# The end of a decoder block on eight cores: the last two norms' diagonals, the order of the last sums, and five unread matmuls

**Profile.** The page is one execution under the profiler, slowest core; times in us unless marked ns, Lnnn a source line. Parts: engine busy times, 40 slices in busy tenths (PEclk is TensorE's granted clock), DMA queues, the critical chain, the costliest instruction groups (busy, mean ns, idle before and its releaser), DMA issues.

```text
span 1031.0 us, 15584 instructions; the slowest of 8 cores (1026.7 to 1031.0 us)
## 1 busy us (share of the span) xinstructions
PE 968.4 (94%) x5598; PEld 452.8 (44%) x5598; DVE 577.3 (56%) x844; ACT 387.6 (38%) x599; POOL 208.1 (20%) x282
## 2 busy tenths in 40 slices
PE   0499999999999999999999999999999999999995
PEld 0344444444444444444444444444444444444444
DVE  0346868685878787878877621244212243253654
ACT  3366545453545454545267611100111100233233
POOL 3000322232121212122564210000100001123214
PEclk9799999999999999999999999999999999999997
DMA  9980472767352535042812252200622202210222
GB/s 205 184 217 1 70 116 25 121 80 92 58 97 90 120 111 99 1 62 34 122 31 42 42 82 41 39 3 1 93 42 41 41 1 38 34 52 32 82 82 83
DMA packets 44651, 72.26 MB, mean 70 GB/s; under 512 B 19600, under 2 KB 21904, under 8 KB 42528
## 3 DMA queue, kind: packets, MB, share of 16 engines
q0 software_dynamic: 21600, 45.36, 29.2%
q1 hardware_dynamic: 22976, 25.91, 8.2%
HBM read 108.15 MB, written 8.45 MB: 113 GB/s over the span
## 4 chain that ended last, share of the span: by engine, by line
PE 77%; DVE 9%; DMA 4%; issue 4%; ACT 3%; POOL 2%; DVEq 0%; ACTq 0%; POOLq 0%
PE psum L993 29%; PE psum L610 27%; PE psum L1009 14%; DMA wadaB<-w_ada_l 4%; DVE rden L787 3%; PE psum L762 3%; PE psum L935 2%; POOL acc L927 2%; PE psum L738 1%; DVE cv L685 1%; DVE nrm L788 1%; DVE pT L750 1%; DVE cv L693 1%; DVE xres L1041 1%; PE psum L469 0%
## 5 line engine op out<-in xcount | busy, mean ns | idle before, releaser
L610 PE MATMUL psum<-h,ws 128*128 128x512 bf16 (+1 forms) x1744 | 370.0, 364 | 5.1 <-ACT kT L621 1.4
L993 PE MATMUL psum<-h,fws 128*128 128x512 bf16 x1408 | 305.9, 379 | 0.0
L610 PEld LDWEIGHTS psum<-h,ws 128*128 128x128 bf16 x1744 | 160.1, 98 | 181.9 <-issue 29.5
L993 PEld LDWEIGHTS psum<-h,fws 128*128 128x128 bf16 x1408 | 137.8, 98 | 167.8 <-issue 2.9
L1003 DVE TENSOR_TENSOR mg<-psum,sg 128x512 bf16<-128x512 f32 (+1 forms) x89 | 60.8, 684 | 192.7 <-PE psum L993 188.2
L1001 ACT ACTIVATE sg<-psum 128x512 bf16<-128x512 f32 (+1 forms) x89 | 52.5, 592 | 308.8 <-PE psum L993 308.7
L1009 PE MATMUL psum<-mg,fwo 128*128 128x512 bf16 (+1 forms) x760 | 153.2, 363 | 0.7 <-DVE mg L1003 0.7
L787 DVE RECIPROCAL rden<-rden 128x256 f32<-128x256 f32 x64 | 111.9, 1749 | 12.0 <-ACT rden L785 11.3
L1016 DVE SCALAR_TENSOR_TENSOR xres<-psum,modc,xres 128x512 f32<-128x512 f32 (+1 forms) x104 | 73.4, 709 | 76.5 <-PE psum L1009 76.5
L801 POOL TENSOR_TENSOR mg<-nrm,cv 128x256 bf16<-128x256 f32 x64 | 53.7, 839 | 298.0 <-DVE nrm L790 155.5
L1009 PEld LDWEIGHTS psum<-mg,fwo 128*128 128x128 bf16 x760 | 74.3, 98 | 78.9 <-issue 1.2
(11 more groups left out here) (102 smaller groups left out, 699.3 us busy)
## 6 DMA issues: line engine op xcount, KB each, us to landing
ws<-w_in_l POOLq DMA_DIRECT2D x50, 256.0 KB, 6.5
fws<-w_fi_l POOLq DMA_DIRECT2D x44, 256.0 KB, 5.0
wadaB<-w_ada_l POOLq DMA_DIRECT2D x20, 512.0 KB, 8.5
xres<-xtok SPq DMA_DIRECT2D x8, 1024.0 KB, 10.8
xres<-xt SPq DMA_DIRECT2D x8, 1024.0 KB, 7.7
out<-xres SPq DMA_DIRECT2D x12, 512.0 KB, 3.1
fwo<-w_fo_l POOLq DMA_DIRECT2D x22, 256.0 KB, 8.1
wadaA<-w_ada_l POOLq DMA_DIRECT2D x4, 512.0 KB, 21.6
```

The lines of the kernel that those rows point to most:

```text
L610: P.op("pe", [lambda e, k=k: e.matmul(bank(b)[:, 0:n], lhsT=WS[s * 1024 + k * 128, s * 1024 + (k + 1) * 128], rhs=hk(k, col, n), start=(k ...
L993: P.op("pe", [lambda e, k=k, w=w, wo=wo, b=b: e.matmul(bank(b), lhsT=w[wo + k * 128, wo + (k + 1) * 128], rhs=hk(k, 128 + tt * 512, 512), ...
```

**Old kernel.**

| what | value |
|---|---|
| time, median of 3 runs | 1032.03 us (1031.71 to 1032.1) |
| the profiled execution's own time | 1032.74 us |
| its span on the slowest core | 1031.0 us (the cores: 1026.7 to 1031.0) |
| TensorE busy | 968.4 us, 94% of the span |
| VectorE, ScalarE, POOL busy | 56%, 38%, 20% |
| mean granted TensorE clock, by core | 0.985 to 0.995 |
| POOL's last addition of squares | 1015.25 to 1015.99 us |
| the last eight products on VectorE | from 1021.50 us, 3.22 us |
| stores of the last tile issued | 1019.28 to 1025.18 us |

**Task.**

```python
gu = h @ w_ffn_in[l]
g_part, u_part = jnp.split(gu, 2, axis=-1)
x = x + ga2 * ((jax.nn.silu(g_part) * u_part) @ w_ffn_out[l])
...
y = xf * lax.rsqrt(jnp.mean(xf * xf, axis=-1, keepdims=True) + EPS)   # rms_norm(x, g_final)
return (y * g.astype(jnp.float32)).astype(x.dtype)
```

**Modification.** In `rstd_short` the diagonal is made in pieces of 128 tokens, one instruction each: for the first half (`early`) both on ScalarE, for the second half one on VectorE and one on ScalarE. The argument `late`, which told the scheduler to hold the first half's spreading matmul back, is gone. In the second half five matmuls of 128x128 by 128x512, whose result nothing reads, follow on the last one-column sum; they write to PSUM bank 5.

```diff
@@ -475,28 +475,36 @@
                 P.op("dve", lambda e, i=i: e.reciprocal(out=bank(b)[:, i:i + 128], in_=d[o + i, o + i + 128]),
                      reads=[d.iv(o + i, o + i + 128)], writes=[pv_(b)], cost=0.9, prio=P.prio + 8)
 
-        def rstd_short(srcs, n, sd, b, late):
+        def rstd_short(srcs, n, sd, b, early):
 
 
             nk = n // 128
+            mark = []
             d, o = sd
             last = len(srcs) - 1
             for m, (t, a) in enumerate(srcs):
-                P.op("pe", [lambda e, m=m, t=t, a=a, i=i: e.matmul(bank(b)[:, i:i + 1], lhsT=t[a + i * 128, a + (i + 1) * 128],
+                mark.append(P.op("pe", [lambda e, m=m, t=t, a=a, i=i: e.matmul(bank(b)[:, i:i + 1], lhsT=t[a + i * 128, a + (i + 1) * 128],
                                                                    rhs=ONESF.t[:, 0:1], start=(m == 0 and i == 0),
                                                                    stop=(m == last and i == nk - 1), skip_group_check=True) for i in range(nk)],
-                     reads=[ONESF.iv(), t.iv(a, a + n)], writes=[pv_(b)], cost=0.25 * nk)
+                     reads=[ONESF.iv(), t.iv(a, a + n)], writes=[pv_(b)], cost=0.25 * nk))
             P.op("act", lambda e: e.activation(out=d[o, o + nk], in_=bank(b)[:, 0:nk], func=AF.Sqrt, bias=EPSC.t[:], scale=1.0 / D),
                  reads=[pv_(b), EPSC.iv()], writes=[d.iv(o, o + nk)], cost=0.3)
             P.op("dve", lambda e: e.reciprocal(out=d[o + 8, o + 8 + nk], in_=d[o, o + nk]),
                  reads=[d.iv(o, o + nk)], writes=[d.iv(o + 8, o + 8 + nk)], cost=0.16)
-            P.op("dve", lambda e: e.tensor_tensor(out=d[o + 512, o + 512 + n].rearrange("p (i t) -> p i t", i=nk),
-                                                  in0=IDENT.t[:].rearrange("p (o t) -> p o t", o=1).to_broadcast([128, nk, 128]),
-                                                  in1=d[o + 8, o + 8 + nk].rearrange("p (i o) -> p i o", o=1).to_broadcast([128, nk, 128]),
-                                                  op=ALU.mult),
-                 reads=[IDENT.iv(), d.iv(o + 8, o + 8 + nk)], writes=[d.iv(o + 512, o + 512 + n)], cost=0.1 + n / 900)
+            for i in range(nk):
+                io = dict(reads=[IDENT.iv(), d.iv(o + 8, o + 8 + nk)], writes=[d.iv(o + 512 + i * 128, o + 640 + i * 128)], cost=0.25)
+                if early or i % 2:
+                    P.op("act", lambda e, i=i: e.activation(out=d[o + 512 + i * 128, o + 640 + i * 128], in_=IDENT.t[:], func=AF.Copy,
+                                                            scale=d[o + 8 + i, o + 9 + i]), **io)
+                else:
+                    P.op("dve", lambda e, i=i: e.tensor_scalar(out=d[o + 512 + i * 128, o + 640 + i * 128], in0=IDENT.t[:],
+                                                               scalar1=d[o + 8 + i, o + 9 + i], scalar2=None, op0=ALU.mult), **io)
+            if not early:
+
+                P.op("pe", [lambda e: e.matmul(bank(5), lhsT=FO[0, 128], rhs=FO[0, 512], start=True, stop=True) for _ in range(5)],
+                     reads=[FO.iv(0, 512)], writes=[pv_(5)], cost=1.1, after=(mark[-1],))
             P.op("pe", [lambda e: e.matmul(bank(b)[:, 0:n], lhsT=ONESF.t[:], rhs=d[o + 512, o + 512 + n], start=True, stop=True)],
-                 reads=[ONESF.iv(), d.iv(o + 512, o + 512 + n)], writes=[pv_(b)], cost=4 * n / 2400 + 0.1, lat=late)
+                 reads=[ONESF.iv(), d.iv(o + 512, o + 512 + n)], writes=[pv_(b)], cost=4 * n / 2400 + 0.1)
 
 
         def stats(src, a, nblk, s0, out, engs=("act",)):
@@ -1026,7 +1034,7 @@
             if n == 512:
                 rstd_of((ACC, (i % 2) * 512), n, (RS, ro), 1.5, sb)
             else:
-                rstd_short([(ACC, (i % 2) * 512)] + list(more), n, (RS, ro), sb, 0.0 if len(on_dve) == 8 else 1.5)
+                rstd_short([(ACC, (i % 2) * 512)] + list(more), n, (RS, ro), sb, len(on_dve) < 8)
             if n < 512 and len(on_dve) < 8:
                 P.op("act", lambda e: e.activation(out=RS[ro + 768, ro + 768 + n], in_=bank(sb)[:, 0:n], func=AF.Copy),
                      reads=[pv_(sb)], writes=[RS.iv(ro + 768, ro + 768 + n)], cost=act_us(n))
```

**Outcome.** The edit hardly moved the run time (-0.21%).

| what | before | after |
|---|---|---|
| time, median | 1031.99 us | 1029.81 us |
| ratio, 95% interval | | 0.9979 [0.9972, 0.9987] |
| the profiled execution's own time | 1032.74 us | 1029.09 us |
| its span on the slowest core | 1031.0 us | 1027.4 us |
| from the last w_ffn_out matmul to the span's end, all cores | 15.52 to 15.62 us | 13.60 to 13.67 us |

The change made the kernel faster by 2.2 us (0.13 to 0.28%). The last three rows of the table carry the study. They count on each of the eight cores from the end of its last w_ffn_out matmul, which takes out what earlier parts of the kernel differ by.

What follows compares the result with a forecast made beforehand. The prediction took TensorE's chain of sums and spreading matmuls, followed by VectorE's last products and stores, to set the end. Its terms 0.54 + 0.2 + 0.35, about 1.1 us under 1032.03, gave 1030.9 us, range 1030.2 to 1031.8.

Steps and rivals of the forecast that it cites:

- To more than 0.2%: Whole kernel: faster by over 0.2% would need 2.1 us, more than all terms together; chance 0.05.
- the first one: Last microseconds from 1016.0 us: waits run through TensorE's sums and spreading matmuls; VectorE's last products and stores only follow.
- The first half's spreading matmul leaves the chain, 0.54 us: TensorE between the sums: this matmul goes into an idle gap ahead of POOL's last addition's end, saving 0.54 us.
- the second eight sums keep the clock, 0.2 us: TensorE's second eight sums, 1.23 us against 1.02: ending earlier, they may keep the full clock, saving 0.2 us.
- Splitting the second half's diagonal over two engines counts 0: Second half's diagonal: splitting shortens a 0.44 us step but adds a hop, counted 0.
- the hop that the forecast weighed: Second half's diagonal: the hop added by using two engines, set against shortening a 0.44 us step; net 0.
- The five unread matmuls just fit: TensorE between sums and last spreading matmul: five take 1.17 us at full clock, within the 1.29 us there.
- with one chance in two hold the clock, 0.35 us: Last spreading matmul: falls from 1.21 to 0.54 us if the five hold the clock; 0.67 us, one half counted, 0.35.
- The forecast's way to slower: Clock falls before the five matmuls: they take 2.34 us, push the spreading matmul 1.05 us back; 1032.5 us; slower: 0.03.

Runs made afterwards that it cites:

- the second half's part of the change alone: Kernel before plus the second half's diagonal split over VectorE and ScalarE and the five unread matmuls, first half as before: 1030.23 us, ratio 0.9999.
- the first half's part alone: Changed kernel with the second half's diagonal made by one VectorE instruction, as before, and no five unread matmuls: 1028.65 us, ratio 0.9983.

**Why the prediction was wrong.**

The kernel became faster by 2.2 us (ratio 0.9979), where 1.1 us was forecast, 1030.9 us in a range from 1030.2 to 1031.8; 1029.81 us was measured. To more than 0.2% the forecast gave a chance of 0.05; 0.21% was measured, with an interval from 0.13 to 0.28%.

- **The step that failed** was the first one: that the end of the program is set by the chain through TensorE's sums, the second half's spreading matmul and VectorE's last products, and that products and stores "can only follow" and move with it. The end was set by POOL. Its DRAIN, the instruction with which an engine closes the program, ended 8.1 us after its last product on every core of both kernels, and all engines waited for it; when every store had landed, 2.1 to 2.8 us were still to go to that end before the change and 1.8 to 2.2 us after it. POOL's last work is six of the first half's products, which need the first half's factors. With the spreading matmul ahead of the last sums, these products ended 5.3 us after the last w_ffn_out matmul instead of 7.2 to 7.3 us, and the span's end moved from 15.6 to 13.6 us after that matmul. One more POOL instruction, of 0.61 us with 0.14 us of idle time ahead of it, whose result nothing reads, moved that end 0.7 us back, and two products fewer on POOL moved it 1.4 us forward. That is the main cause, and it is shown.
- **The first half's spreading matmul leaves the chain, 0.54 us, and the second eight sums keep the clock, 0.2 us.** Taken together the two sizes held: on core 3 sums and spreading matmul together had taken 1018.92 - 1016.12 = 2.80 us, and the sixteen sums alone took 1.94 us, 0.86 us less against the 0.74 us forecast. But this counted for the second half's products, which had slack. The worth of moving that matmul lay in what it lets start, the first half's products, which began 1.8 us earlier. The forecast had no term for them.
- **Splitting the second half's diagonal over two engines counts 0.** It was worth 0.2 us, by another way than the hop that the forecast weighed: VectorE's 256-wide diagonal slowed POOL's six products beside it from 4.14 to some 4.3 us. With the second half's part of the change alone the span's end came 0.2 us earlier, and the first half's part alone gave 0.2 us less than the whole.
- **The five unread matmuls just fit, and with one chance in two hold the clock, 0.35 us.** They neither helped nor hurt the time: without them the span's end stayed at 13.6 us after the last w_ffn_out matmul. Nor did they keep the clock on every core: on core 3 it fell as they began, they took 2.30 us, and the last spreading matmul waited for them. The forecast's way to slower, in which the five are slow and push the last spreading matmul back, thus occurred on this core. It cost nothing there, because POOL's DRAIN came later still.
- **The way the number came out.** Of the 1.9 us that the span's end moved, about 1.5 are the order on TensorE: with the first half's diagonal left on VectorE and the rest of the change kept, POOL waited 0.8 us for the factors instead of 2.3. About 0.2 are the building on ScalarE, which brought that wait to 0.55 us, and about 0.2 POOL's products, shortened by the split of the second half's diagonal. The forecast's number fell 1.1 us short because it added up another path's savings. The time's 2.2 us agree within their interval, 1.3 to 2.9 us.

The trace before held the warning: the chain of waits stopped 6.3 us before the span's end, and on the eight cores the second half's products began 5.5 to 6.1 us after the last w_ffn_out matmul while the span always ended 15.5 to 15.6 us after it.

**What to carry to other kernels.**

Compare the last step of a chain of waits with the span's end; where several us are missing, look up the closing instructions of each engine, and see which DRAIN the others wait for. On several cores, take each core's distances from a common event: a step that varies while the end does not is off the path. Here POOL's six products had to end early, not for the sake of their stores, which had time to spare, but because 8.1 us of closing DRAIN followed on them.

**What the runs showed of the hardware.**

- POOL's closing DRAIN ends 8.07 to 8.09 us after POOL's last instruction, in 64 cases (eight cores of eight kernels, unrounded times of the traces), whether the last one was the sixth product, the fourth or an unread one. VectorE's DRAIN (3.02 us) began beside its last products and ended 0.05 us after them, ScalarE's (0.27 to 0.42 us) ended 0.03 to 0.04 us after its last instruction, and SyncE's took 7 to 13 ns. What POOL does in this time no run shows.
- VectorE and POOL slowed each other, now the one and now the other: beside POOL's products the 256-wide diagonal took 0.43 us on core 3 of the kernel before, where the six products took 4.38 us, and 0.81 us on core 0 with the first half's part alone, where they took 4.32; without it they took 4.13 to 4.15 us. The Trainium skill, "SBUF — State Buffer", section "SBUF: two separate sides", says that a VectorE instruction with two SBUF inputs and a POOL instruction that reads SBUF lock a shared port pair against each other for a whole instruction. The diagonal has two such inputs, and the trace agrees in kind: one product of the six was longer, 0.90 to 0.96 us against 0.72. That the ports are the cause no run shows.
- The clock fell on some cores and not on others in the same program: in the changed kernel the five matmuls, right behind the same sixteen sums, took 1.24 us on core 0 and 2.30 us on core 3.
